# The first modulation product on four column tiles of the TensorE array, in an eight-core DiT block kernel

## What was changed

The stationary operand is laid out anew in `cpad` (128 x 16 x 32): for each of the 16 row blocks 32 columns, of which the first two are those of `cT` and 30 are zero. VectorE clears it at the start, ScalarE fills it behind the SiLU, and TensorE's first wait is for that. Within a transfer, row block k is multiplied on column tile k of the array: 32 columns of the array, whose output is partitions 32k to 32k + 31 of the bank. Each tile adds up four products (one for each s), and so rows 32k and 32k + 1 hold a quarter of the sum. The count of matmuls (128), what each streams (512 columns) and all transfers stay. ScalarE copies all 128 partitions of the bank, `mrows` has 128 partitions, and the turn is no transpose any more but a matmul with a constant `fold_quarters()` (128 x 2), which turns and adds the four quarters; it comes in two more columns of `vecs`.

```diff
-V_ALL = V_FW + 3 * FC
+V_FOLD4 = V_FW + 3 * FC
+V_ALL = V_FOLD4 + 2
...
-    mrows = at("mrows", [2, 8, 512], 112)
+    mrows = at("mrows", [P, 8, 512], 112)
+    cpad = at("cpad", [P, KT, 32], 178)
...
-            own_chain.mark(nc.scalar.activation(cT[:], cT[:], ACT.Silu))
+            own_chain.after(nc.scalar.activation(cT[:], cT[:], ACT.Silu))
+            act.wait_ge(dve_own, 1)
+            own_chain.mark(nc.scalar.activation(cpad[:, :, 0:2], cT[:].rearrange("p (b k) -> p k b", b=2), ACT.Copy))
...
-                nc.scalar.activation(mrows[:, j, :], ps[0:2, j % 2, :], ACT.Copy).then_inc(rows_kept, 1)
+                nc.scalar.activation(mrows[:, j, :], ps[:, j % 2, :], ACT.Copy).then_inc(rows_kept, 1)
...
+            own_chain.mark(nc.vector.memset(cpad[:], 0.0))
...
-                    mm = nc.tensor.transpose(ps[:, 4 + j // 2, 2 * n:2 * n + 2], mrows[:, j, e * P:(e + 1) * P], ident[0:2, 0:2])
+                    mm = nc.tensor.matmul(ps[:, 4 + j // 2, 2 * n:2 * n + 2], mrows[:, j, e * P:(e + 1) * P],
+                                          vecs[:, V_FOLD4:V_FOLD4 + 2], start=True, stop=True)
...
-            pe.wait_ge(act_own, 1)
+            pe.wait_ge(act_own, 2)
...
-                        kt = 4 * s + k
-                        mm = nc.tensor.matmul(ps[0:2, j % 2, :], cT[:, kt:kt + KT + 1:KT], wada[:, s, k, :],
-                                              start=(kt == 0), stop=(kt == KT - 1))
+                        mm = nc.tensor.matmul(ps[32 * k:32 * k + 32, j % 2, :], cpad[:, 4 * s + k, :], wada[:, s, k, :],
+                                              start=(s == 0), stop=(s == 3))
...
+def fold_quarters():
+
+    fold = np.zeros((P, 2), np.float32)
+    for p in range(0, P, 32):
+        fold[p, 0] = fold[p + 1, 1] = 1.0
+    return fold
```

More of the change, by code:

```diff
@@ L2071 @@
     vecs = np.concatenate([columns(b_ada[0:2 * D]), columns(g_q[0]), columns(g_kv[0]), columns(g_hn[0]),
-                           columns(ml_conv_w[0]), columns(ml_conv_b[0]), columns(ffn_conv_b[0]), columns(ffn_conv_w[0])], axis=1)
+                           columns(ml_conv_w[0]), columns(ml_conv_b[0]), columns(ffn_conv_b[0]), columns(ffn_conv_w[0]),
+                           fold_quarters()], axis=1)
     ada01 = tiled(w_ada[:, 0:2 * D], KT).reshape(P, 4, 4, 8, 512).transpose(3, 1, 0, 2, 4).reshape(2, 4, 4, P, 2048).swapaxes(0, 1).reshape(8, 4, P, 2048)
```

## The program it belongs to

```python
mod   = silu(c)     @ w_ada + b_ada      # 6 rows of 2048 for the latent tokens
mod_c = silu(c_ctx) @ w_ada + b_ada      # the same weights, for the context tokens
h  = x   * (1 + mod[1])   + mod[0]       # modulate
hc = ctx * (1 + mod_c[1]) + mod_c[0]
z, zc = h @ w_in, hc @ w_in              # one projection for attention and mLSTM
# latent attention and a bidirectional mLSTM on z, zc; their joint output projection y
x1 = layer_norm(alpha * x + mod[2] * y)
f  = conv_ffn(x1 * (1 + mod[4]) + mod[3])
out = layer_norm(alpha * x1 + mod[5] * f)
```

## The kernel as it stood

| | us |
|---|---|
| time before, median of 3 runs (1166.3 to 1175.28) | 1168.35 |
| profiled execution: span of the slowest core (core 5) | 1170.0 |
| spans of the 8 cores | 1151.9 to 1170.0 |
| TensorE busy in the span | 1000.7 |
| VectorE, GpSimd, ScalarE busy | 776.2, 530.2, 457.8 |
| traffic | 315.78 MB, mean 270 GB/s |

### Profiler output for the unedited kernel

The page is one execution under the profiler, slowest core; times in us unless marked ns, Lnnn a source line. Parts: engine busy times, 40 slices in busy tenths (PEclk is TensorE's granted clock), DMA queues, the critical chain, the costliest instruction groups (busy, mean ns, idle before and its releaser), DMA issues.

```text
span 1170.0 us, 13395 instructions; the slowest of 8 cores (1151.9 to 1170.0 us)
## 1 busy us (share of the span) xinstructions
PE 1000.7 (86%) x4548; PEld 645.1 (55%) x4548; DVE 776.2 (66%) x604; ACT 457.8 (39%) x448; POOL 530.2 (45%) x288
## 2 busy tenths in 40 slices
PE   5989979979789989989889978788889998878875
PEld 0111178867688777366678644455555555544442
DVE  0022233977478899687675587787888878777776
ACT  0022222133111111332222344357777677766662
POOL 0000077843878678868840072225654665440000
PEclk9889979989899999986678878789999999999898
DMA  8889877846688686696258896479999999999991
GB/s 269 293 288 313 288 234 266 267 145 212 213 277 286 238 284 227 245 311 253 90 153 289 257 280 234 180 261 338 345 338 334 338 341 344 342 339 338 342 366 37
DMA packets 60419, 315.78 MB, mean 270 GB/s; under 512 B 7217, under 2 KB 7861, under 8 KB 36015
## 3 DMA queue, kind: packets, MB, share of 16 engines
q1 hardware_dynamic: 44223, 256.19, 64.4%
q0 software_dynamic: 9216, 33.56, 8.9%
q10 hardware_dynamic: 6912, 25.17, 6.3%
HBM read 314.26 MB, written 0.57 MB: 269 GB/s over the span
## 4 chain that ended last, share of the span: by engine, by line
PE 47%; DMA 19%; DVE 19%; issue 8%; ACT 5%; DVEq 0%; ACTq 0%; SPq 0%; POOLq 0%; POOL 0%
PE ps L1820 15%; DVE ring_lo L1325 8%; DMA ring<-stream 8%; PE ps L1448 7%; DMA wada<-ada 5%; PE ps L1473 5%; DMA raw<-z_w 4%; ACT s_hi L908 3%; DVE dve_acc L1102 3%; PE ps L1804 3%; PE ps L1472 2%; PE ps L1487 2%; DMA dve_w<-ada 2%; DVE w_lo L1015 1%; PE ps L1539 1%
## 5 line engine op out<-in xcount | busy, mean ns | idle before, releaser
L1325 DVE TENSOR_TENSOR ring_lo<-ring,s_hi 128x2048 fp32r<-128x2048 f32 (+1 forms) x154 | 363.7, 2391 | 90.1 <-ACT s_hi L908 89.9
L908 ACT ACTIVATE s_hi<-ring 128x2048 fp32r<-128x2048 f32 (+1 forms) x154 | 282.0, 1845 | 131.3 <-PE ps L1820 91.3
L631 POOL TENSOR_TENSOR pool_acc<-pool_acc,pool_w 128x1024 f32<-128x1024 f32 x60 | 167.4, 2790 | 9.0 <-POOL pool_w L628 0.5
L1820 PE MATMUL ps<-s_hi,x_st 128*128 128x512 f32 (+1 forms) x352 | 142.4, 410 | 33.3 <-DVE ring_lo L1325 33.1
L628 POOL TENSOR_TENSOR pool_w<-pool_w,cT_s 128x1024 f32<-128x1024 f32 x60 | 129.7, 2161 | 22.5 <-DMA pool_w<-ada 20.9
L1448 PE MATMUL ps<-wada,cT_s 128*2 128x512 f32 x256 | 120.3, 631 | 22.6 <-DMA wada<-ada 22.6
L1820 PE MATMUL ps<-ring_lo,x_st 128*64 128x512 f32 (+1 forms) x352 | 136.6, 398 | 0.0
L608 POOL DMA_DIRECT2D pool_w<-ada x64 | 38.2, 597 | 209.5 <-PE ps L1435 145.9
L1102 DVE SCALAR_TENSOR_TENSOR dve_acc<-dve_w,cT_s,dve_acc 128x1024 f32<-128x1024 f32 x45 | 108.3, 2406 | 5.1 <-DMA dve_w<-ada 3.2
L1820 PEld LDWEIGHTS ps<-s_hi,x_st 128*128 128x128 f32 (+1 forms) x352 | 57.9, 164 | 80.5 <-issue 53.5
L1820 PE MATMUL ps<-s_hi,h_st 128*128 128x512 f32 x176 | 74.7, 424 | 27.4 <-DVE ring_lo L1325 25.6
(11 more groups left out here) (271 smaller groups left out, 1888.4 us busy)
## 6 DMA issues: line engine op xcount, KB each, us to landing
ring<-stream SPq DMA_DIRECT2D x148, 1024.0 KB, 13.9
wada<-ada SPq DMA_DIRECT2D x32, 1024.0 KB, 10.7
pool_w<-ada POOLq DMA_DIRECT2D x64, 512.0 KB, 5.2
raw<-z_w SPq DMA_DIRECT2D x56, 512.0 KB, 6.2
dve_w<-ada ACTq DMA_DIRECT2D x48, 512.0 KB, 5.3
late_w<-ada SPq DMA_DIRECT2D x16, 512.0 KB, 9.5
wv<-w_v SPq DMA_DIRECT2D x16, 512.0 KB, 5.2
xT_s<-xT SPq DMA_DIRECT2D x4, 1536.0 KB, 12.9
```

The source lines that it names most:

```text
L631: nc.gpsimd.tensor_tensor(acc[:], acc[:], pool_w[:, k % 2, :], ALU.add).then_inc(pool_own, 1)
L908: nc.scalar.activation(s_hi[:, n % HI, cols], ring[SLOT_OF[n]][:, cols], ACT.Copy).then_inc(s_hi_ready, 1)
L1325: nc.vector.tensor_tensor(ring_lo[SLOT_OF[n]][:, cols], ring[SLOT_OF[n]][:, cols], s_hi[:, n % HI, cols].bitcast(F32), ALU.subtract).then_ ...
L1820: mm = nc.tensor.matmul(dst[0:rows, :], lhs, w[:, cols], start=first and p == 0, stop=last and p == len(stationary) - 1)
```

## On the chip

The kernel needs nearly the same time, 0.39% less.

The changed kernel takes 1164.08 us (median of 20 runs, 1158.75 to 1192.23) where the kernel before takes 1169.17 in the same comparison (median of 20, 1164.93 to 1192.66). The ratio is 0.9961, with a 95% interval of 0.9945 to 0.9976: 4.6 us faster (2.8 to 6.4), surely faster and under 1%. Later comparisons of the same kernel on other chips gave 0.9936 and 0.9933, gains of 7.5 and 7.9 us (intervals 4.8 to 10.3 and 4.6 to 11.2), so that the forecast of 6 us lies between. The upper ends of the lists are disturbed runs, which the ratio leaves out. The profiled execution has its slowest core, core 0, at 1167.3 us.

The account below looks back on a forecast made before the run. TensorE and the weight transfers lead the first stage by turns. After 10 us, 39.0 MB at 330 GB/s complete at 130.9; 1.8 and 2.2 us more end the stage at 134.9, not 139.9; 1168.35 less 6 gives 1162 us, range 1154 to 1172.

Parts of the forecast that it names:

- Rate: Weight transfers of the first stage once TensorE no longer holds them up: 330 GB/s, between bounds of 323 and 340.
- Lag of a completion: Last weights: a transfer is complete 2.7 us after its bytes' turn, so at 130.9 us instead of 128.2.
- Work on the last transfer: TensorE's matmuls on the last weights after they land: 1.8 us, with 0.87 and 3.5 as the ends.
- The turns: Behind the last matmul: two turns of 1.0 us and some 0.2 between, 2.2 us where it was 1.2.
- Stage end: End of the last turn on core 0: 134.9 us where it was 139.9, a gain of 5.0 us.
- Neighbours: Last turns on other cores: core 5 from 145.9 to near 135 us, core 4 gaining 2 us from 136.8.
- Carry: Behind the stage: its gain comes through one to one to the end of the kernel.
- The slowest core: Whole spans: core 0 slowest at 1164.6 us, core 5 near 1159, core 4 at 1156; profiled time falls by 5.4.
- rival 1: Stage transfers reach the stream's 340 GB/s and the completion lag vanishes: gain 11.2 us, 1157 us; chance 0.15.
- The second (tiles take turns): Column tiles don't overlap, a transfer still costs TensorE 3.47 us: 0 to 5 us slower, 1171 us; chance 0.06.
- The third (lower clock): TensorE at 1.2 GHz with two-way overlap takes 3.5 us a transfer: nothing gained, 1169 us; chance 0.07.
- The fourth (loads exposed): Weight loads no longer hidden, 4.2 us a transfer on TensorE: stage ends 17 us later, 1185 us; chance 0.05.

Follow-up runs that it names:

- one tile: The changed kernel with all four row blocks of a transfer on column tile 0 and the old transpose: 1172.5 us, 0.9979 of the kernel before.
- The run with less to transfer: The changed kernel without three quarters of the bytes of the last group's four weight transfers: 1156.51 us, 0.9859 of the kernel before.

## Review

### Why the prediction was right

The forecast was 1162 us against 1168.35, 6 us faster; the measured gain is 4.6 us, and the main mechanism was the one forecast: the tiles take TensorE out of the lead, and the transfers set the end. Several terms under it were wrong and met by luck. TensorE and the transfers led by turns, its 120 us hid transfers of almost the same length, and with TensorE out of the way the stage ends when the weights have come. The terms, on core 0:

- **Rate.** Taken as 330 GB/s, measured 338 from 10 to 125 us. The upper row (340 at share 1.00) was the nearer one. This term was mis-sized by 8 GB/s, 2.8 us of the 118 us. On the other two chips the cores of the changed kernel drew 334 and 330 GB/s in the mean and ended the stage at 135.9 and 137.3, so that the size of this error is that of one chip.
- **Lag of a completion.** Taken as 2.7 us. By the same working the last weights' bytes were due at 125.9 (39.16 MB at 338 GB/s behind 10 us) and landed at 129.4: 3.5. A third row at hand, group 7 at 124.81, would have given 4.0. The start was 0.16 MB behind besides, 0.5 us. So TensorE had its last weights at 129.54, not 130.9. That a transfer's parts don't end together is the prediction's reason for the lag; no run here tests it.
- **Work on the last transfer.** Taken as 1.8 us, measured 1.93. The number was right by two errors. The step "that halves the time" failed. In the transfer at 49.80 the first records of all four tiles start within 20 ns, and their second ones together 0.43 us later; four tiles work at once and take 1.06 us at 2.4 GHz. The clock was 1.2 GHz at the last transfer, which doubled it.
- **The turns.** Taken as 2.2 us from the last matmul to the end, measured 3.5 (131.47 to 134.99). The row they were priced by, L1910, ran at the higher clock. A turn is 0.95 to 1.05 us at 2.4 GHz and 1.87 at 1.2. I had expected stretches at the lower clock and yet priced the tail without it: 1.3 us too little.
- **Stage end.** 134.9 expected, 134.99 measured: minus 1.4 for the landing, plus 0.1 and plus 1.3 for the tail. It came out to a tenth because errors of opposite sign met.
- **Neighbours.** Core 5 "near 135": 135.16. Core 4 gained 3.0 us where I said 2. All last turns lay within 132 to 137 us. The spread is 1.9 us in place of 9.1, and it came back with one tile (8.0 us), so that it hangs on the overlap of tiles. That the coupling of transfers and TensorE made it is argued. What the traces add is that neighbours part: from 50 to 125 us core 4 drew 341 GB/s and core 5 only 300 in the kernel before, and with one tile the stage ends of cores 0 to 7 were 143.7 and 138.9, 135.8 and 143.7, 142.0 and 138.5, 142.8 and 138.9.
- **Carry.** Taken as one to one. The run with less to transfer agrees, 9.5 us of stage for 9.0 us of time. In the means over the cores 5.5 us at the stage end became 4.9 at the split and 6.5 in the span.
- **The slowest core.** Core by core the forecast missed: core 0's gain was 4.9 us at the stage end, 4.05 at the split and only 2.3 in the span (1169.6 to 1167.3, where 1164.6 was forecast), while cores 5 and 4 ended at 1157.5 and 1147.4 (forecast 1159 and 1156). The profiled time so fell by 2.7 us, not 5.4. These are single executions, and what happened to core 0 behind the stage is open. The 6 us fit the medians of the three comparisons; the sum for core 0's span is not borne out.
- **Chances.** Half of rival 1 and a tenth of the forecast make 0.14, not 0.16.

Of the rivals, the first (more rate) held for its half: 338 GB/s is nearly its 340, but the lag did not vanish. The second (tiles take turns) is refuted by 1.06 us; the run with one tile shows TensorE's timeline as it would have been. The third (lower clock) had the clock right, 1.93 us in nearly every transfer, but that is below the 3.1 us of the transfer because four tiles overlap; with the two-way overlap that I assumed it would have been near the truth. The fourth (loads exposed) is refuted: in the transfer at 49.80 loads of 106 to 109 ns start while matmuls on other tiles run, and the four matmuls take 1.06 us all the same.

The Trainium skill, "TensorE: Matmul & The Clock Gate", Part 3 (The mechanism), says that loads overlap with matmuls in flight only for another row group. By that sentence 1.06 us would be impossible, since eight records one after another alone are 3.47 us; the measurement decides. In Part 3 (Measured speedup vs the span model) the Trainium skill has 2.38x for three column tiles, and the 3.3x for four here (3.47/1.06) is in line with it.

### What to carry to other kernels

Where an engine is nearly always busy, work out how long its inputs alone need at the rate of a saturated stretch: the distance from there to the stage's length is about all that a faster engine can give (here 62 us of TensorE time were taken away for 5). Here the stage that two resources led by turns ran below the rate of the transfers alone (323 for 338 GB/s), and its end varied from core to core; taking one clearly out of the lead gave the rest. Then move what the end doesn't need behind what it does, and price the tail of a stage at the clock that the engine will have when it mostly waits.

### What the runs showed of the hardware

- Four 32-column tiles of float32 matmuls (128 x 512 moving) run at once: 3.47 us for four matmuls on one tile, 1.91 on two, 1.06 on four, at 2.4 GHz.
- In the first profile of the changed kernel all eight cores drew 335 to 339 GB/s from 10 to 125 us, at shares of 0.99 to 1.00, where they had drawn 303 to 330 at 0.93 to 0.98. Core 0 had 324 at a share of 0.99 before and 340 at 0.99 after (50 to 125 us). A share near 1 is no proof that the rate has no room.
- A transfer can complete well behind the time that the mean rate gives for its bytes: 2.0 to 4.0 us in the kernel before, 3.5 for the last weights of the changed kernel.
- The granted clock in the rows can't be trusted on every core. On core 4 of the changed kernel it reads 1.00 from 50 to 125 us, while its transfers and turns take the 1.93 and 1.87 us of the lower clock, like core 0's at 0.58. The first line is that stretch, the others a turn and a transfer in it:

```profile
50.00:125.00 75.00, 47.14 (x200) 13.24 (x192) 20.68 (x42) 19.33 (x29) 0.00 (x0) 1.00 1.00 339
```

```profile
100.10 1.87 PE L1440 MATMUL ps<-vecs,mrows 128*128 128x2 f32 x8
101.90 1.93 PE L1453 MATMUL ps<-wada,cpad 128*32 128x512 f32 x8
```

Read the clock off the duration of an instruction whose length at both clocks is known.
